# Two-layer encoder on eight cores: the grouped softmax steps of layer 1 placed between the matmuls of the differential value projection

## The chip, the cores and the metric

The kernel runs as one program on the 8 cores of one Trainium2 chip. The metric is device time in microseconds (us) of the slowest core; lower is better. The kernel before has a median of 867.8 us over 3 runs (867.2 to 869.0).

## What is computed

Two requests (a prompt of 256 tokens, a sample of 512) pass through two encoder layers with shared weights, all in float32. In each layer one input projection makes the queries, keys and values of two head groups: grouped-query attention (8 query heads, 2 key and value heads, axial rotary positions, normalised queries and keys), and differential attention (4 heads, each the difference of two softmax maps over one value of width 128).

```python
def encoder_layer(x, ...):
    h = rms_norm(x, attn_norm, NORM_EPS)
    q_g, k_g, v_g, q_d, k_d, v_d = jnp.split(h @ w_in, SPLITS, axis=-1)
    q_g, k_g = axial(rms_norm(q_g)), axial(rms_norm(k_g))      # 8 heads, 2 heads of 64
    o_g = softmax(q_g k_g^T / 8) v_g                            # grouped
    q_d, k_d = apply_rope(q_d), apply_rope(k_d)                 # 4 heads x 2 maps
    p = softmax(s1) - lam * softmax(s2)                         # differential
    o_d = rms_norm(p @ v_d, diff_sub_norm) * (1 - lambda_init)
    x = x + concat([o_g, o_d]) @ w_out
    gate, up = jnp.split(rms_norm(x, ffn_norm) @ w_gate_up, 2, axis=-1)
    return x + (silu(gate) * up) @ w_down
```

A last RMS norm follows. The model width is 1024, the input projection has 2304 columns, the feed-forward width is 2816.

## The kernel before

**Sharing.** Each core holds 512 tokens as four row tiles of 128 (the prompt's cores hold its two tiles twice), computes layer 0 for all four, and in layer 1 the keys and values of all four but the queries, the output projection and the feed-forward of its own tile alone (`NQ = (4, 1)`). No core waits for another.

**Products.** Every float32 product is three matmuls of halves (high by high, low by high, high by low: L1368 to L1370 for a projection unit, that is one chunk of weights by one row tile; L1460 for scores, twice three). Weights stream from HBM in chunks of 512 KB. SP issues a load into a raw slot (`load_weights`, L505) as soon as the chunk that had the slot is split; ACT writes the high half (`high`, L652), DVE the low half (`low`, L934), three chunks ahead of PE in the projections and five in the feed-forward (`split_beside`). The tables `STREAM`, `RAW_SLOT` and `RAW_BEFORE` fix the order and the slots. There are 6 raw slots; from the chunk out(1, 0, 3) on there are 17: three in the space of `x`, six in that of `hT` (open once the last value unit of layer 1 is projected, `proj_done`), two in `stage` (open once the last value is split, `v2_done`).

**Layer 1.** `ITEMS[1]` is its order: two chunks of the grouped keys and values (KV), then four rounds of one chunk each of the grouped queries (Q), the differential keys (DK) and the differential queries (DQ), then four chunks of the differential values (DV), each of them by four row tiles: 16 units. `transpose_rotated` (L1412) brings rotated queries and keys into columns, `copy_qkT` (ACT) and `heads_low` (DVE, L986) split them. Then eight attention steps follow: the grouped pairs e = 0 to 3 and the differential heads e = 4 to 7 (`attention_step` on PE, ACT and DVE). A grouped step is: scores, `row_max` (DVE, L1123), `exp` (ACT, L748), transposes of the probabilities (L1465), their high half (ACT, L753) and low half (DVE `probT_low`, L1144), the product with the values (L1473, 20 matmuls for a head), `take_product` (DVE, L1165). A differential step has in addition `combine` (DVE, L1128 to L1139), `take_output` (ACT, L769), a scaling of the output by its norm on POOL (L596), a transpose of the mix (PE, L1528), and `mixT_high` and `mixT_low` (ACT L760, DVE L1157). The values' remainders are split in three parts (`value_rest` L1064, `second_part` L734, `third_part` L1070) inside the steps. The output projection (8 chunks), the feed-forward (44 chunks of gate and up in six groups, 22 of down) and the last norm end the program. From the first diff step on, each of the engines runs its own list in program order, and waits on semaphores only.

**Start.** The gain vector of the first norm is spread over the partitions by a matmul (L1708), copied to SBUF by DVE (L1245), and used for the first rows (`normed_row`, L950). PE transposes the rows (L1395), ACT and DVE split the transposed rows (`transposed_high`, `transposed_low`, L979); between them stands the split of the first weight chunk.

## Time and profile before

| | us | share of the span |
|---|---|---|
| median of 3 runs | 867.8 | |
| the profiled execution | 867.4 | |
| its span (slowest core; the others 860.6 to 864.9) | 865.6 | 100% |
| PE busy | 830.3 | 96% |
| PE weight loads, beside it | 684.0 | 79% |
| DVE busy | 526.3 | 61% |
| ACT busy | 404.8 | 47% |
| POOL busy | 90.3 | 10% |
| PE's share of the chain that ended last | | 80% |

The span is the time from the first to the last instruction on the slowest core; 1.8 us of the execution's own time lie around it. The busy time of an engine counts work and not waiting, and the granted clock of TensorE is full in nearly all of the span's slices. In the span's last fifth the DMA share is 1.0 for long, and 0.1 to 0.5 in most of the stretch before.

### The profile page before, as it was taken

How to read it: one execution, taken by the hardware profiler on the slowest of the kernel's cores; microseconds unless marked ns; L12 is line 12 of the kernel's file. 1: busy time of each engine (PE TensorE's matmuls, PEld its weight loads, DVE VectorE, ACT ScalarE, POOL GpSimd, SP SyncE). 2: the span in 40 equal slices, each digit the busy share in tenths (PEclk: the TensorE clock that was granted, in tenths of full speed). 3: DMA queues.
4: the chain of work that ended last, by engine and by line, in shares of the span. 5: the costliest groups of instructions: out<-in, count | busy, mean ns of one | idle time of the engine just before them, and what ended most of it. 6: DMA issues, size and time to landing. Idle time of an engine off the chain costs nothing.

```text
span 865.6 us, 12586 instructions; the slowest of 8 cores (860.6 to 865.6 us)
## 1 busy us (share of the span) xinstructions
PE 830.3 (96%) x5046; PEld 684.0 (79%) x5046; DVE 526.3 (61%) x754; ACT 404.8 (47%) x714; POOL 90.3 (10%) x154
## 2 busy tenths in 40 slices
PE   6899999998999999999999999999999998799996
PEld 5787887866788988888888888888888786678885
DVE  5657569899744644334334334334268598799995
ACT  5443439888732522213213213213145538688873
POOL 2133002137311000000000000000011000300000
PEclk9999999999999999999999999999999999999999
DMA  8833330000042543333333333323115725799991
GB/s 214 245 98 99 96 89 11 3 2 2 1 98 73 121 148 98 98 97 98 98 98 98 97 98 98 97 98 98 49 50 148 209 57 147 222 304 316 323 315 53
DMA packets 85580, 102.99 MB, mean 119 GB/s; under 512 B 3473, under 2 KB 53009, under 8 KB 85522
## 3 DMA queue, kind: packets, MB, share of 16 engines
q1 hardware_dynamic: 84944, 100.09, 40.1%
q0 software_dynamic: 576, 2.10, 0.9%
q8 instruction: 40, 0.66, 0.3%
q14 instruction: 18, 0.15, 0.1%
q10 hardware_dynamic: 2, 0.00, 0.0%
HBM read 101.65 MB, written 0.52 MB: 118 GB/s over the span
## 4 chain that ended last, share of the span: by engine, by line
PE 80%; DVE 11%; DMA 2%; ACT 2%; issue 2%; SPq 1%; POOL 1%; DVEq 0%; POOLq 0%; ACTq 0%
PE bank L1368 14%; PE bank L1370 14%; PE bank L1369 14%; PE bank L1617 9%; PE bank L1619 9%; PE bank L1618 9%; PE bank L1473 3%; DVE neg_max L1123 2%; DMA w_raw<-in_w_in 2%; PE bank L1465 2%; DVE probT L1144 2%; DVE w_lo L934 2%; PE bank L1460 2%; DVE stage L1139 1%; PE bank L1412 1%
## 5 line engine op out<-in xcount | busy, mean ns | idle before, releaser
L652 ACT ACTIVATE w_hi<-w_raw 128x1024 fp32r<-128x1024 f32 x161 | 168.7, 1059 | 308.5 <-PE bank L1619 149.9
L934 DVE TENSOR_TENSOR w_lo<-w_raw,w_hi 128x1024 fp32r<-128x1024 f32 x161 | 194.6, 1224 | 159.5 <-ACT w_hi L652 157.4
L1368 PE MATMUL bank<-w_hi,hT 128*128 128x512 f32 (+1 forms) x448 | 172.4, 385 | 3.9 <-DVE hT L979 2.0
L1370 PE MATMUL bank<-w_hi,hT 128*128 128x512 f32 (+1 forms) x448 | 167.9, 375 | 0.0
L1369 PE MATMUL bank<-w_lo,hT 128*128 128x512 f32 (+1 forms) x448 | 167.9, 375 | 0.0
L1617 PE MATMUL bank<-hT,w_hi 128*128 128x512 f32 (+1 forms) x368 | 140.0, 381 | 0.1
L1618 PE MATMUL bank<-hT,w_hi 128*128 128x512 f32 (+1 forms) x368 | 139.8, 380 | 0.0
L1619 PE MATMUL bank<-hT,w_lo 128*128 128x512 f32 (+1 forms) x368 | 139.8, 380 | 0.0
L1368 PEld LDWEIGHTS bank<-w_hi,hT 128*128 128x128 f32 x448 | 85.8, 192 | 19.5 <-DVE hT L979 3.0
L1370 PEld LDWEIGHTS bank<-w_hi,hT 128*128 128x128 f32 x448 | 85.7, 191 | 15.2
L1369 PEld LDWEIGHTS bank<-w_lo,hT 128*128 128x128 f32 x448 | 85.9, 192 | 13.4
L1368 PE MATMUL bank<-w_hi,actT_hi 128*128 128x512 f32 x220 | 85.9, 391 | 0.2 <-DVE actT_lo L1225 0.2
L1370 PE MATMUL bank<-w_hi,actT_lo 128*128 128x512 f32 x220 | 85.6, 389 | 0.0
L1369 PE MATMUL bank<-w_lo,actT_hi 128*128 128x512 f32 x220 | 85.6, 389 | 0.0
L1617 PEld LDWEIGHTS bank<-hT,w_hi 128*128 128x128 f32 x368 | 69.2, 188 | 13.3 <-DVE hT L979 0.4
L1618 PEld LDWEIGHTS bank<-hT,w_hi 128*128 128x128 f32 x368 | 69.2, 188 | 13.1
L1619 PEld LDWEIGHTS bank<-hT,w_lo 128*128 128x128 f32 x368 | 69.2, 188 | 13.1
L1473 PEld LDWEIGHTS bank<-v,probT 128*128 128x128 f16 x1200 | 50.1, 98 | 16.8 <-issue 8.9
L1473 PE MATMUL bank<-v,probT 128*128 128x64 bf16 (+1 forms) x1200 | 55.8, 202 | 5.9 <-DVE probT L1144 4.1
L1238 DVE TENSOR_TENSOR x<-x,bank 128x512 f32<-128x512 f32 x48 | 32.7, 686 | 44.7 <-PE bank L1370 44.7
L748 ACT ACTIVATE stage<-bank,neg_max 128x512 f32<-128x512 f32 x80 | 54.3, 688 | 8.9 <-DVE neg_max L1123 8.8
L1123 DVE TENSOR_REDUCE neg_max<-bank 128x2 f32<-128x1024 f32 x40 | 48.4, 1214 | 0.9 <-PE bank L1460 0.9
(119 smaller groups left out, 932.8 us busy)
## 6 DMA issues: line engine op xcount, KB each, us to landing
w_raw<-in_w_gate_up SPq DMA_DIRECT2D x75, 512.0 KB, 6.3
w_raw<-in_w_down SPq DMA_DIRECT2D x37, 512.0 KB, 5.5
w_raw<-in_w_in SPq DMA_DIRECT2D x36, 512.0 KB, 5.0
w_raw<-in_w_out SPq DMA_DIRECT2D x13, 512.0 KB, 4.5
stage<-in_w_gate_up SPq DMA_DIRECT2D x7, 512.0 KB, 7.2
x<-in_w_gate_up SPq DMA_DIRECT2D x6, 512.0 KB, 9.8
x<-in_w_down SPq DMA_DIRECT2D x6, 512.0 KB, 10.1
x<-in_x_seq SPq DMA_DIRECT2D x4, 512.0 KB, 7.4
```

Source lines behind the costliest of these rows:

```text
L652: act.activation(w_hi[SPLIT_SLOT[n]][:, :], w_raw[RAW_SLOT[n]], ACT.Copy).then_inc(w_hi_done.sem, 1)
L748: act.activation(prob[:, b, h, :], bank[:, 2 * b + h, :], ACT.Exp, bias=neg_max[:, b, h:h + 1], accum_out=row_sum[:, e % ROWS, h:h + 1]).t ...
L934: dve.tensor_tensor(w_lo[s][:, :], w_raw[RAW_SLOT[n]], w_hi[s][:, :].bitcast(F32), ALU.subtract).then_inc(w_lo_done.sem, 1)
L1123: dve.tensor_reduce(neg_max[:, b, :], bank[:, 2 * b:2 * b + 2, :], AX.X, ALU.max, negate=True).then_inc(max_done.sem, 1)
L1238: dve.tensor_tensor(xs, xs, bank[:, down_bank(g, c, t), :], ALU.add).then_inc(down_added.sem, 1)
L1368: pe.matmul(out, a_hi, b_hi, start=first, stop=False)
L1369: pe.matmul(out, a_hi, b_lo, start=False, stop=False)
L1370: return pe.matmul(out, a_lo, b_hi, start=False, stop=last)
L1473: last = pe.matmul(out, probT[:, b, a, k, :], v[i][:, k, vcol:vcol + width], start=(k, a, i) == terms[0], stop=(k, a, i) == terms[-1])
L1617: pe.matmul(o, hi[:, k, :], a_hi, start=k == 0, stop=False)
L1618: pe.matmul(o, hi[:, k, :], a_lo, start=False, stop=False)
L1619: last = pe.matmul(o, lo[:, k, :], a_hi, start=False, stop=k == KT - 1)
```

## The change

Layer 1's order becomes KV, then Q, DQ, DK for chunks 0 and 1, then Q2, DQ2, Q3, DQ3, DK2, DK3. With that the grouped queries and the first keys are ready ahead of the values. The 16 value units are then not run chunk by chunk, but row tile by row tile, by a new function `steps_beside_values` on PE, ACT and DVE, which puts the four grouped steps between them: scores of step e+1, rotation of the keys of tile e, probabilities of step e, one value unit, the product of step e, the first probabilities of step e+1, two value units. The grouped steps now have one pair of score banks, one bank for transposed probabilities and one output bank, and a buffer of their own for probabilities (`stage[6:8]`); the four grouped mixes are transposed together in the first differential step. The scores of e = 4 and 5 and their `combine` come before that step. The splits of three chunks of the output projection, out(1, 0, 0) to out(1, 0, 2), move from the value projection into the differential steps e = 4, 5, 6. The raw slots of `x` open eight chunks into layer 1, slots go to the one that was free the longest, and out(1, 0, 3) has a slot in `hT` where it had one in `x`. At the start, DVE's copy of the gain falls away (the norm reads the gain from its PSUM banks), and the split of the first transposed rows comes before that of the first weight chunk.

```diff
+    ITEMS[1] += [(G_Q, _c, [], _kv[2:] if _c == 3 else [], []), (G_DQ, _c, [], [], [])]
+    if _c < 2:
+        ITEMS[1] += [(G_DK, _c, _kv[2 * _c:2 * _c + 2], [], _kv[:2] if _c == 1 else [])]
+ITEMS[1] += [(G_DK, 2, [(G_DQ, 0)], [], []), (G_DK, 3, [], [(G_Q, 0)], [])]
+ITEMS[1] += [(G_DV, _c, [_dk[_c]], [], []) for _c in range(4)]
...
+MORE_X = AT["in", 1, G_Q, 2]
+    _open = list(range(RAW)) + (EXTRA_X if _n >= MORE_X else []) + (EXTRA_HT + EXTRA_STAGE if _n >= MORE_RAW else [])
...
@@ attention_step of ACT
                 elif e < steps(l):
                     probT_high(l, e, 0, e % 2, map_scale[:, l:l + 1])
+                    if e == first_diff and l:
+                        second_part(l, G_DV, T - 1)
                     if e + 2 < steps(l):
                         for h in range(2):
                             exp(l, e + 2, h)
+                    if l and e < first_diff + 3:
+                        split_beside("in", l, G_DV, e - first_diff + 1)
...
@@ start of ACT, and likewise of DVE
+                    transposed_high(0, 0, 0)
                     high(0)
-                    transposed_high(0, 0, 0)
...
@@ start of DVE
-                    for c in range(2):
-                        dve.wait_ge(first_gain_spread.sem, c + 1)
-                        dve.tensor_copy(gain[:, 0, c * COLS:(c + 1) * COLS],
-                                        bank[:, c, :]).then_inc(first_gain_done.sem, 1)
...
@@ attention_step of DVE
                     if e < steps(l):
                         probT_low(l, e, 0, e % 2, map_scale[:, l:l + 1])
+                    if e == first_diff and l:
+                        third_part(l, G_DV, 3)
+                    if l and e < first_diff + 3:
+                        split_beside("in", l, G_DV, e - first_diff + 1)
...
@@ DVE
+            def steps_beside_values():
+                heads_low(l, G_DQ, 0)
+                split_beside("in", l, G_DV, 0)
+                row_max(l, 0)
+                rotate(l, G_DK, 0)
+                inverse_sums(l, 0)
+                probT_low(l, 0, 0, 0, P_SCALE)
+                for e in range(last):
+                    row_max(l, e + 1)
+                    heads_low(l, G_DK, e)
+                    probT_low(l, e, 1, 1, P_SCALE)
+                    rotate(l, G_DK, e + 1)
+                    take_product(l, e)
+                    inverse_sums(l, e + 1)
+                    probT_low(l, e + 1, 0, 0, P_SCALE)
+                    if e < 2:
+                        value_rest(l, G_DV, e)
+                    if e:
+                        third_part(l, G_DV, e - 1)
...
+                combine(l, last + 1)
+                combine(l, last + 2)
+                value_rest(l, G_DV, 3)
...
@@ PE
+            def steps_beside_values():
+                slots = [(c, t) for t in range(T) for c in range(4)]
...
+                for e in range(last + 1):
+                    if e < last:
+                        scores(l, e + 1)
+                    if e:
+                        output_gone(l, e - 1)
+                    transpose_rotated(l, G_DK, e)
+                    pe.wait_ge(exp_done.sem, exp_done.at(l, 2 * e + 1))
+                    pe.wait_ge(pT_lo[0].sem, pT_lo[0].at(l, e))
+                    transpose_prob(l, e, 1, 1)
+                    project_values(1)
+                    if e == last:
+                        pe.wait_ge(*rotated_gone(l, ROTATED[l][G_DK, T - 1]))
+                        scores(l, last + 1)
+                    grouped_product(l, e, 0)
+                    grouped_product(l, e, 1)
+                    if e < last:
+                        first_probabilities(e + 1)
+                    project_values(2)
+                scores(l, last + 2)
+                project_values(1)
```

PE's list, the grouped steps of layer 1: before, after the last value unit.

```order
L1370 MATMUL bank<-w_hi,hT 128x512
L1465 MATMUL bank<-ident,stage 128x128 x4
L1460 MATMUL bank<-k_hi,q_hi 128x512 x2
L1460 MATMUL bank<-k_lo,q_hi 128x512 x2
L1460 MATMUL bank<-k_hi,q_lo 128x512 x2
L1465 MATMUL bank<-ident,stage 128x128 x4
L1473 MATMUL bank<-v,probT 128x64 x20
L1465 MATMUL bank<-ident,stage 128x128 x4
L1460 MATMUL bank<-k_hi,q_hi 128x512 x2
L1460 MATMUL bank<-k_lo,q_hi 128x512 x2
```

PE's list, a grouped step of the change (its lines 1474 to 1476 are a value unit's matmuls, 1518 the rotation's transposes, 1573 scores, 1578 the probabilities' transposes, 1586 the products):

```order
L1573 MATMUL bank<-k_hi,q_hi 128x512 x2
L1573 MATMUL bank<-k_lo,q_hi 128x512 x2
L1573 MATMUL bank<-k_hi,q_lo 128x512 x2
L1518 MATMUL bank<-ident,stage 128x128 x4
L1578 MATMUL bank<-ident,stage 128x128 x4
L1474 MATMUL bank<-w_hi,hT 128x512
L1475 MATMUL bank<-w_lo,hT 128x512
L1476 MATMUL bank<-w_hi,hT 128x512
L1474 MATMUL bank<-w_hi,hT 128x512
L1475 MATMUL bank<-w_lo,hT 128x512
L1476 MATMUL bank<-w_hi,hT 128x512
L1586 MATMUL bank<-v,probT 128x64 x40
L1578 MATMUL bank<-ident,stage 128x128 x4
```

The step's product, its transposes and its scores now stand with value units between them (a unit is two groups of three such matmuls).

DVE's list, the differential steps of layer 1 from the first `row_max` in them, before:

```order
L1123 TENSOR_REDUCE neg_max<-bank 128x2
L1128 RECIPROCAL inv_sum<-row_sum 128x2
L1136 SCALAR_TENSOR_TENSOR ratio<-row_sum,lam_dif,inv_sum 128x1
L1139 SCALAR_TENSOR_TENSOR stage<-stage,ratio 128x512
L1155 TENSOR_TENSOR hT<-bank,hT 128x128
L1144 SCALAR_TENSOR_TENSOR probT<-bank,map_scale,probT 128x512
L1123 TENSOR_REDUCE neg_max<-bank 128x2
L1128 RECIPROCAL inv_sum<-row_sum 128x2
L1136 SCALAR_TENSOR_TENSOR ratio<-row_sum,lam_dif,inv_sum 128x1
L1139 SCALAR_TENSOR_TENSOR stage<-stage,ratio 128x512
L1155 TENSOR_TENSOR hT<-bank,hT 128x128
L1144 SCALAR_TENSOR_TENSOR probT<-bank,map_scale,probT 128x512
```

and of the change (1004 is the low half of a weight chunk, 1196 `row_max`, 1201 to 1212 `combine`, 1217 `probT_low`, 1226 `mixT_low`, 1135 `value_rest`, 1141 `third_part`):

```order
L1135 TENSOR_TENSOR stage<-bank,v 128x512
L1196 TENSOR_REDUCE neg_max<-bank 128x2
L1226 TENSOR_TENSOR hT<-bank,hT 128x512
L1217 SCALAR_TENSOR_TENSOR probT<-bank,map_scale,probT 128x512
L1141 TENSOR_TENSOR v<-stage,v 128x512
L1004 TENSOR_TENSOR w_lo<-x,w_hi 128x1024
L1196 TENSOR_REDUCE neg_max<-bank 128x2
L1201 RECIPROCAL inv_sum<-row_sum 128x2
L1209 SCALAR_TENSOR_TENSOR ratio<-row_sum,lam_dif,inv_sum 128x1
L1212 SCALAR_TENSOR_TENSOR stage<-stage,ratio 128x512
L1217 SCALAR_TENSOR_TENSOR probT<-bank,map_scale,probT 128x512
L1004 TENSOR_TENSOR w_lo<-x,w_hi 128x1024
```

A low half of weights now stands behind each of the first three `probT_low`, the first step's `value_rest` and `third_part` are there, and the four grouped `mixT_low` are one.

DVE's list, the program's start, before and of the change (1021 is `normed_row`, 1050 `transposed_low`, 1004 the low half of the first chunk):

```order
L1245 COPY gain<-bank 128x512 x2
L950 SCALAR_TENSOR_TENSOR stage<-x,rstd,gain 128x1024 x2
L934 TENSOR_TENSOR w_lo<-w_raw,w_hi 128x1024
L979 TENSOR_TENSOR hT<-bank,hT 128x512 x2
```

```order
L1021 SCALAR_TENSOR_TENSOR stage<-x,rstd,bank 128x1024 x2
L1050 TENSOR_TENSOR hT<-bank,hT 128x512 x2
L1004 TENSOR_TENSOR w_lo<-w_raw,w_hi 128x1024
```

The two copies are gone, and the transposed rows are split ahead of the weight chunk.

## Rows read from the trace of the kernel before

**Rows 1.** Windows: length, busy by engine (instructions), granted clock, DMA share, GB/s.

```profile
692.00:719.00 27.00, 26.81 (x135) 21.57 (x134) 24.88 (x39) 11.53 (x18) 0.00 (x0) 1.00 0.19 52
...
719.00:736.00 17.00, 14.37 (x226) 10.99 (x225) 14.93 (x30) 14.97 (x39) 0.00 (x0) 1.00 0.65 187
...
736.00:753.00 17.00, 12.27 (x121) 9.96 (x121) 11.72 (x24) 10.68 (x35) 6.97 (x12) 0.98 0.83 240
```

**Rows 2.** PE's timeline, value projection: start us, us, line, operation, count.

```profile
657.62 0.40 PE L1368 MATMUL bank<-w_hi,hT 128*128 128x512 f32 x1
...
680.55 0.39 PE L1370 MATMUL bank<-w_hi,hT 128*128 128x512 f32 x1
...
713.16 1.04 PE L1412 MATMUL bank<-ident,stage 128*128 128x128 f32 x8
...
713.95 0.47 PE L1368 MATMUL bank<-w_hi,hT 128*128 128x512 f32 x1
...
718.63 0.39 PE L1370 MATMUL bank<-w_hi,hT 128*128 128x512 f32 x1
```

**Rows 3.** PE's timeline, one grouped step of layer 1.

```profile
722.66 0.63 PE L1465 MATMUL bank<-ident,stage 128*128 128x128 f32 x4
...
723.22 0.50 PE L1460 MATMUL bank<-k_hi,q_hi 64*128 64x512 f32 x2
...
724.12 0.76 PE L1473 MATMUL bank<-v,probT 128*128 128x64 bf16 x20
...
724.71 0.63 PE L1465 MATMUL bank<-ident,stage 128*128 128x128 f32 x4
```

**Rows 4.** DVE's timeline, differential steps of layer 1 (in brackets: idle before, releaser).

```profile
735.01 0.15 DVE L1128 RECIPROCAL inv_sum<-row_sum 128x2 f32<-128x2 f32 x1
...
736.33 0.68 DVE L1070 TENSOR_TENSOR v<-stage,v 128x512 bf16<-128x512 f32 x1
...
746.63 0.35 DVE L1157 SCALAR_TENSOR_TENSOR hT<-bank,sub_gain,hT 128x128 fp32r<-128x128 f32 x1 [1.64 <-ACT hT L760]
...
747.39 0.75 DVE L1144 SCALAR_TENSOR_TENSOR probT<-bank,map_scale,probT 128x512 f16<-128x512 f32 x1 [0.41 <-ACT probT L753]
...
749.29 1.23 DVE L934 TENSOR_TENSOR w_lo<-x,w_hi 128x1024 fp32r<-128x1024 f32 x1 [1.16 <-ACT w_hi L652]
...
750.44 0.35 DVE L1157 SCALAR_TENSOR_TENSOR hT<-bank,sub_gain,hT 128x128 fp32r<-128x128 f32 x1
```

**Rows 5.** POOL's timeline, end of the differential steps.

```profile
749.23 1.69 POOL L596 TENSOR_SCALAR mix<-mix,orstd 128x128 f32<-128x128 f32 x1
...
751.81 0.60 POOL L596 TENSOR_SCALAR mix<-mix,orstd 128x128 f32<-128x128 f32 x1
```

**Rows 6.** PE's timeline, output projection and the last weight chunk.

```profile
752.60 0.77 PE L1368 MATMUL bank<-w_hi,hT 128*128 128x512 f32 x1
...
857.03 0.39 PE L1368 MATMUL bank<-w_hi,actT_hi 128*128 128x512 f32 x1
```

**Rows 7.** SP's timeline, weight loads that wait for stage buffers.

```profile
737.03 0.88 SPq L505 DMA_DIRECT2D stage<-in_w_gate_up  x2
```

**Rows 8.** Windows of the weight stream (columns as in Rows 1).

```profile
738.00:754.00 16.00, 11.48 (x112) 9.65 (x112) 10.07 (x22) 10.66 (x33) 6.97 (x12) 0.95 0.94 278
...
755.00:757.00 2.00, 2.00 (x9) 1.58 (x8) 1.99 (x3) 1.30 (x2) 0.00 (x0) 0.78 0.11 10
...
765.00:845.00 80.00, 79.81 (x366) 65.87 (x365) 74.77 (x69) 65.36 (x69) 1.17 (x2) 1.00 1.00 318
...
805.00:815.00 10.00, 10.00 (x46) 8.29 (x45) 9.46 (x9) 7.91 (x8) 0.00 (x0) 1.00 1.01 339
...
846.00:848.00 2.00, 1.46 (x13) 1.26 (x12) 2.00 (x3) 0.49 (x2) 0.00 (x0) 1.00 0.17 66
```

**Rows 9.** ACT's and PE's timeline, fifth weight chunk of the program.

```profile
33.73 1.06 ACT L652 ACTIVATE w_hi<-w_raw 128x1024 fp32r<-128x1024 f32 x1 [5.81 <-DMA w_raw<-in_w_in]
...
35.45 0.62 PE L1368 MATMUL bank<-w_hi,hT 128*128 128x512 f32 x1 [1.87 <-ACT stage L727]
```

More of the change, by code:

```diff
@@ L188, in steps, with beside, score_bank, prob_bank @@
     return PAIRS * NQ[l]
+FIRST_DIFF = [GQ * _n for _n in NQ]
+BEFORE_STEPS = len(ITEMS[1]) - 4
+def beside(l, e):
+    return l == 1 and e < FIRST_DIFF[1]
+def score_bank(l, e):
+    return 0 if beside(l, e) else 2 * (e % 2)
+def prob_bank(l, e, b):
+    return 2 if beside(l, e) else 4 + b
+def output_bank(l, e):
+    return 3 if beside(l, e) else 6 + e % 2
 def mixed_at(l, e):
-    for p in range(PAIRS):
+    if l and e <= FIRST_DIFF[l]:
+        return GQ - 1 if e == FIRST_DIFF[l] else None
+    for p in range(GQ if l else 0, PAIRS):
         if (p + 1) * NQ[l] - 1 + (2 if p < GQ else 3) == e:
@@ L1188, in attention_step @@
                 else:
-                    if e == T:
-                        third_part(l, G_DV, e - 1)
                     if e + 2 < steps(l):
                         row_max(l, e + 2)
-                    if e + 1 < steps(l):
+                    if e + 1 < steps(l) and not (l and e == first_diff):
                         combine(l, e + 1)
@@ L1257, in _ @@
                     lambdas()
-                for g, c, rotated, before, behind in ITEMS[l]:
+                for g, c, rotated, before, behind in ITEMS[l][:BEFORE_STEPS if l else None]:
                     split_beside("in", l, g, c)
+                    if l and (g, c) == (G_DQ, KT // PROJ[G_DQ][2] - 1):
+                        head_scale(l, G_Q, 0)
                     for u in before if l else []:
@@ L1269, in _ @@
                     if c == KT // PROJ[g][2] - 1:
-                        early = 2 * l if g == G_DV else 0
-                        for t in range(early):
-                            value_rest(l, g, t)
                         if g == G_DV:
@@ L1459, in scores @@
                         own = slice(h * HD, (h + 1) * HD)
-                        last = pe.matmul(bank[:, 2 * b + h, :], q[own, :], k[own, :], start=i == 0, stop=i == 2)
+                        last = pe.matmul(bank[:, b + h, :], q[own, :], k[own, :], start=i == 0, stop=i == 2)
                 last.then_inc(scores_done.sem, 1)
@@ L1508, in diff_product @@
                 p = e // NQ[l]
-                output_gone(l, e - 2)
+                if not beside(l, e - 2):
+                    output_gone(l, e - 2)
                 mixT_gone(l, e)
@@ L1523, in transpose_mix @@
                     pe.wait_ge(mix_diff.sem, mix_diff.at(l, last_step - GQ * nq))
+                if l and p < GQ:
+                    values_gone(l, 2 + e % 2)
+                    for i in range(GQ):
+                        last = pe.transpose(bank[:, BANK_T + e % 2, i * P:(i + 1) * P], mix_of(l, i), ident[:, :])
+                    last.then_inc(mix_tr.sem, GQ)
+                    return
                 output_gone(l, min(e - 2, steps(l) - 1))
@@ L1707, in _ @@
             for c in range(2):
[L1708 removed]
+                pe.matmul(bank[:, 4 + c, :], ones, first_gain[:, c * COLS:(c + 1) * COLS], start=True,
                           stop=True).then_inc(first_gain_spread.sem, 1)
@@ L1725, in _ @@
                             transpose_rows(l, 0, t + 2)
-                for g, c, _, before, behind in ITEMS[l]:
+                for g, c, _, before, behind in ITEMS[l][:BEFORE_STEPS if l else None]:
                     if l and g == G_KV:
                         continue
-                    late = l > 0 and g == G_DV and c == 3
-                    for u in before if not late else []:
+                    for u in before:
                         transpose_rotated(l, *u)
@@ L1736, in _ @@
                             rows_ready(l, t)
-                        if late and t == 2:
-                            for u in before:
-                                transpose_rotated(l, *u)
-                        if g == G_DV and c == 3 and t == 2 + late:
+                        if g == G_DV and c == 3 and t == 2:
                             pe.wait_ge(*rotated_gone(l, len(ROTATED[l]) - 1))
@@ L1751, in _ @@
                         transpose_rotated(l, *u)
-                for e in range(steps(l) + 1):
+                if l:
+                    steps_beside_values()
+                for e in range(FIRST_DIFF[1] if l else 0, steps(l) + 1):
                     attention_step(l, e)
```

181 lines of the change are left out of this document (128 added, 53 removed).

## The prediction

> **What bounds the kernel now.** I read the profile in this order: the table of busy shares, the chain that ended last, then the windows of layer 1's attention, then the timelines in them, and at the end the weight stream.
>
> PE is busy for 96% of the span and holds 80% of the chain. So a gain needs either fewer matmuls or fewer gaps, and the change has as many matmuls as before. The gaps are in one place. While the differential values are projected, PE is busy for 26.8 of 27.0 us; in the next 34 us, the eight attention steps, it is busy for 14.4 of 17.0 and 12.3 of 17.0 [rows 1]. About 7.4 us of PE's time are lost there, and there alone is something for this change to win. DVE says why: in the grouped steps it is busy for 14.9 of 17.0 us, in the differential ones for 11.7, the rest of it waits inside chains between engines. The reader should also see that DVE is not free before: 24.9 of 27.0 us [rows 1].
>
> The second thing to see is the weight stream. Loads from HBM run at a DMA share of 1.00 and 318 GB/s through the whole feed-forward, and stop by about 846.4 (66 GB/s for 2 us is 0.13 MB, 0.4 us at that pace) [rows 8]. PE uses the last chunk from 857.03 [rows 6]. The stream is behind PE's need by little, so a later stream can turn into the bound.
>
> **The sum, part by part.** It is made against the profiled execution, 867.4 us with a span of 865.6; the median of the runs is 867.8, so 0.4 is added at the end. A measurement of this kernel can tell about 0.2% (1.7 us) from no change.
>
> *Start.* Two copies of 0.7 us and one weight split go out from in front of the first transposed rows; the row chain can begin some 1.7 us earlier. But PE later stops for 1.87 us, until 35.45, behind ACT, which had waited 5.81 us for the fifth weight chunk, landed at 33.73 [rows 9]. The load of that chunk waits for no split. What the row chain gains is lost there. I take 0; the bounds are -1.7 (the load comes earlier by as much, because others ahead of it do) and +0.3 (the first weight chunk is split later by one pair of transposed rows).
>
> *End of the value projection.* I price the new PE list from 657.62, the first wide matmul of layer 1. Seventeen units last from there to 680.78, so 1.362 us each [rows 2], and 40 units (8 of queries, 16 of keys, 16 of values) 54.5 us. Between them now stand six pairs of scores at 0.90 (723.22 to 724.12), eight sets of four probability transposes at 0.5 (0.56 from start to start, with a switch in it), eight products at 0.59 [rows 3], 32 rotation transposes at 0.10 (eight took 0.79) and some 20 switches between kinds of work at 0.08 (0.47 against 0.39 us) [rows 2]. Sum: 54.5 + 5.4 + 4.0 + 4.7 + 3.2 + 1.6 = 73.4, so the last value unit ends at 731.0; with half a us for hand-overs between engines, 731.5. Per grouped step PE has three or four units, one pair of scores, two sets of transposes, two products and four rotations, about 7.9 us. DVE has two `probT_low`, `row_max`, a rotation, the low half of a key and the value parts, about 6.7 us by the same kind of rows (0.6 to 0.66 for 512 columns [rows 4]). It fits under PE, with 1.2 us to spare. Before, the last unit ended at 719.0 [rows 2], and `combine` of the first differential step began at 735.01 [rows 4]; now it begins at about 731.3. **Gain: 3.7 us.**
>
> *Differential steps.* Here DVE sets the pace. From that `combine` to the end of the last `probT_low` (747.39 and 0.66, so 748.05) it takes 13.0 us, of which 1.64 and 0.41 are waits for ACT [rows 4]. The change puts into this stretch three low halves of weights, at 1.15 us each (749.29 to 750.44), and the fourth tile's `value_rest`, priced as its `third_part` at 0.6 (736.33) [rows 4]. One wide `mixT_low` for two narrow ones costs 0.2 more, `take_product` (0.2) leaves the stretch. That is 3.45 + 0.6 + 0.2 - 0.2 = 4.05. Of the waits about 0.45 is used up by the added work, the rest stays, since ACT has the three high halves to do as well (1.06 each [rows 9]). So +3.6: 731.3 + 13.0 + 3.6 = 747.9 against 748.05. **The 3.7 us are given back here.** The bounds are +0 (all three splits fall into waits) and +4.1 (no wait is filled).
>
> *Behind them.* The last output is scaled by POOL, transposed, split, and the output projection starts at 752.60 [rows 6]. The same chain stays. But one scaling in it took 1.69 us beside DVE's weight split of 749.29, another 0.60 alone [rows 5]. With fewer weight splits outstanding at that place I take -0.35. The page "SBUF — State Buffer" of the Trainium skill, section "Who interferes with whom", says why the two may meet: DVE and GpSimd arbitrate for one pair of ports, an exclusive lock that the loser waits for. The trace agrees, 1.69 against 0.60 us. By that rule the moved splits can hold POOL's scalings of the earlier heads, one by 1.1 us (1.69 less 0.60); if that lay on the chain, the time would be 868.0 by it. The sum leaves it out: the 1.64 us that DVE waits before 746.63 [rows 4] would take up one late scaling of an earlier head.
>
> *Weight stream.* The six slots in `hT` still open with the last value unit: at 719.0 before, at 731.5 now. By then the change has 21 of layer 1's 92 chunks loaded, so 71 follow, without a pause: 512 KB at 318 GB/s are 1.65 us [rows 8], 117.2 us in all. The start costs something: eight loads were issued from 737.03 [rows 7] and took until about 754, where eight times 1.65 is 13.2; so about 3.3 more [rows 8]. The last byte lands at 731.5 + 3.3 + 117.2 = 852.0, six us later than now. Needed: 857.03 less the 0.5 of the gain, less 2.5 for the two splits and their hand-overs, so 854.0. Two us are left, and the cost is 0. Bounds: 0 and +2.9 (second rival).
>
> Sum: 0 - 3.7 + 3.6 - 0.35 + 0 = -0.45 against 867.4, so about 866.9; made against the median the same sum gives 867.3. I keep **866.9**, no change that a measurement can tell.
>
> **Rivals.**
>
> *Faster: the moved splits cost DVE nothing.* For it speaks that DVE waits for 1.64 us before 746.63, and that each split waits on ACT alone, not on PE. Against it: in the first two steps DVE shows no waits to fill. If all three fell into waits, the 3.45 us stay won. The need for the last chunk is then 850.5, and the stream has to be at 339 GB/s, as it was from 805 to 815 [rows 8], which lands it at 844.6. Time: 866.9 - 3.5 = 863.4. With the stream at 318 it is 865.0, still faster. Chance 0.24.
>
> *Slower: the stream becomes the bound.* The 62 chunks loaded from 737.03 on were through at 846.4 [rows 7, 8], 1.764 us each with all pauses. At that pace 71 chunks from 731.5 end at 856.8, 2.8 us after the need, and the time is 866.9 + 2.8 = 869.7. The point from which it decides is (854.0 - 734.8) / 71 = 1.68 us a chunk. Against it: a part of that mean are pauses with another reason, as from 755 to 757 (a share of 0.11, 10 GB/s [rows 8]), when a slot in `x` waited for a split of the output projection; in the change such a split comes earlier and the queue is full then. For it: the margin between 1.65 and 1.68 is thin. The page "HBM Reference" of the Trainium skill, section "Specifications (TRN2)", gives about 358 GB/s for a core when both cores of a pair stream; by it a chunk takes an estimated 1.46 us and this rival could not be. The trace, with eight cores streaming, shows 318, and the measurement decides. Chance 0.18.
>
> *Slower: the grouped steps do not fit under the value units.* Chains between engines (scores, maximum, exponential, transposes, both halves, product) run over less than one step now. If each step loses 0.8 us, the loss is 3.2: 870.1. In its favour are the tight single banks; against it the two or three value units between each pair of links. Chance 0.08.
>
> *Faster: the start is not hidden.* If the loads move with the splits, -1.7: 865.2. Chance 0.10. That the change does nothing to the order is excluded by the lists.
>
> **How the numbers follow.** The forecast, no change, has 0.40. Faster: 0.24 + 0.10 = 0.34. Slower: 0.18 + 0.08 = 0.26. The range goes from the first rival's 863.4 to just over the slow ones, 870.3. The forecast's own range is 866.1 to 869.5, and cases on both sides hold the rest.
>
> **What would show it.** In the changed profile: no gap over 0.5 us in PE between 657 and 731, and the last value unit ends near 731.5 (wrong: after 733 the third rival holds). DVE's `combine` of the first differential step near 731.3, the last `probT_low` near 747.9, the three weight splits busy and without waits before them (wrong: if it ends before 746, the first rival). The first matmul of the output projection near 752. A continuous DMA share of 1.0 from about 735 to 852, and no wait of ACT on a weight load near the end (wrong: a wait for DMA before one of the last `w_hi`, second rival). PE's first wait of the program still near 33 to 35, behind a load. A time under 863.4 or over 870.3 would say that a stretch outside these has changed.

## The result and the profile after

The change is slower: the ratio to the kernel before is 1.0081, with a 95% interval of 1.0055 to 1.0108. Its profiled execution has a span of 874.8 us on the slowest core, where the kernel before had 865.6: 9.2 us more. These are two single executions; over many, the ratio amounts to some 7 us. The forecast was 866.9 with a range up to 870.3.

Head and DMA line of the page of the changed kernel:

```profile
span 874.8 us, 12582 instructions; the slowest of 8 cores (864.0 to 874.8 us)
...
PE 834.0 (95%) x5046; PEld 685.3 (78%) x5046; DVE 525.1 (60%) x749; ACT 405.1 (46%) x711; POOL 93.1 (11%) x154
...
DMA  8833230000031733323323323324037003999990
```

PE is busy for 834.0 us, 3.7 more than before with the same 5046 matmuls, and its share falls to 95%. The DMA line is full in five of the last six slices.

Spans and mean granted clock of five of the cores:

```profile
core 0: 865.5 us, clock 0.996
...
core 3: 865.6 us, clock 0.991
...
core 5: 874.2 us, clock 0.991
core 6: 874.8 us, clock 0.989
core 7: 864.0 us, clock 0.997
```

The cores part into two groups, near 865 and near 874 us. What parts them is in the trace of the slowest, core 6. Its windows (columns as in rows 1):

```profile
692.00:733.00 41.00, 40.98 (x353) 31.40 (x354) 29.92 (x54) 21.33 (x44) 0.00 (x0) 1.00 0.01 1
733.00:754.00 21.00, 14.43 (x129) 11.14 (x127) 16.37 (x26) 15.39 (x42) 8.04 (x12) 0.91 0.84 260
765.00:845.00 80.00, 79.01 (x356) 65.05 (x357) 71.94 (x68) 62.40 (x67) 1.21 (x2) 1.00 0.99 319
848.00:854.00 6.00, 0.06 (x1) 0.00 (x0) 4.01 (x5) 3.17 (x3) 0.00 (x0) 0.88 0.83 335
854.00:868.00 14.00, 13.87 (x65) 12.44 (x66) 7.09 (x9) 4.55 (x7) 0.00 (x0) 0.81 0.01 4
```

First, what the change set out to do is there: from 692 to 733 PE is busy for 40.98 of 41.00 us, with all grouped steps in it, where before 7.4 us were lost in 34 [rows 1]. The differential steps follow with 14.4 of 21.0 us. The weight stream then runs at the pace of before (319 against 318 GB/s [rows 8]). But it runs for longer: from 848 to 854 it still moves 335 GB/s, and in this time PE stands still (0.06 us of 6). Before, it had ended by 846.4 [rows 8]. And in the 14 us after that, with no DMA to wait for, the granted clock is 0.81 on average.

PE's timeline on core 6: the first wide matmul, the end of the last value unit, the first differential product, the first matmul of the output projection after the last transpose of the mix, and the transposes of the fifth feed-forward group:

```profile
658.11 0.40 PE L1474 MATMUL bank<-w_hi,hT 128*128 128x512 f32 x1
...
732.48 0.39 PE L1476 MATMUL bank<-w_hi,hT 128*128 128x512 f32 x1
...
738.96 1.40 PE L1586 MATMUL bank<-v,probT 128*128 128x128 bf16 x20 [2.70 <-DVE v L1141]
...
753.90 0.77 PE L1474 MATMUL bank<-w_hi,hT 128*128 128x512 f32 x1
...
854.13 1.12 PE L1850 MATMUL bank<-ident,gated 128*128 128x128 f32 x4 [6.08 <-DVE gated L1330]
854.90 0.56 PE L1474 MATMUL bank<-w_hi,hT 128*128 128x256 f32 x1
```

The last transposes waited 6.08 us for DVE's gated product. Before, the same transposes waited 0.54:

```profile
847.27 0.66 PE L1677 MATMUL bank<-ident,gated 128*128 128x128 f32 x4 [0.54 <-DVE gated L1220]
```

This wait parts the cores: it is 5.06 to 6.90 us on the five late ones and 0.99 to 1.99 on the three early ones. From 733 to 765 us the early cores' loads moved at 310 to 328 GB/s, those of the late ones at 278 to 305; why they differ is not shown.

With these rows the 9.2 us add up. The first wide matmul is at 658.11 and not 657.62 [rows 2]: 0.5. From there to the output projection it takes 95.79 (753.90), before 94.98 (752.60 [rows 6]): 0.8. The wait before the transposes is 5.5 longer. From those transposes to the end of the last matmul it takes 14.3 us (868.45) where it took 12.0 (859.24): 2.35, the price of the lower clock: up to 859.3 the matmuls of 256 columns follow each other every 0.21 us, where it was 0.12 before, and from 859.85 on both kernels take 8.6 us to the end. Together 9.2.

Why DVE's product was late, from the chain that ended last on core 6 (start, length, what):

```profile
840.13 10.94 DMA x<-in_w_down
851.10 1.06 ACT w_hi L691
...
853.33 0.76 DVE gated L1330
854.13 1.12 PE bank L1850 x4
```

and on DVE's timeline, with the rows that answer to rows 4:

```profile
732.47 0.15 DVE L1201 RECIPROCAL inv_sum<-row_sum 128x2 f32<-128x2 f32 x1
...
739.46 1.23 DVE L1004 TENSOR_TENSOR w_lo<-x,w_hi 128x1024 fp32r<-128x1024 f32 x1 [0.60 <-ACT w_hi L691]
...
748.68 0.75 DVE L1217 SCALAR_TENSOR_TENSOR probT<-bank,map_scale,probT 128x512 f16<-128x512 f32 x1
750.59 1.23 DVE L1004 TENSOR_TENSOR w_lo<-w_raw,w_hi 128x1024 fp32r<-128x1024 f32 x1 [1.16 <-ACT w_hi L691]
...
852.19 1.23 DVE L1004 TENSOR_TENSOR w_lo<-x,w_hi 128x1024 fp32r<-128x1024 f32 x1 [1.41 <-ACT w_hi L691]
853.33 0.74 DVE L1330 SCALAR_TENSOR_TENSOR gated<-bank,rstd,silu 128x512 f32<-128x512 f32 x1
```

The gated product at 853.33 was in DVE's list behind the low half of a weight chunk (852.19), that behind ACT's high half (851.10), and that behind a load which SP issued at 840.13 and which took 10.94 us. This is the chunk of row_down 17, the fifth from the end of the stream. It is not needed by PE for another group of matmuls; only the order of the lists ties the gated product to it.

### The profile page after: what moved, and what is told of

The parts are those of the page before. It is cut to its first block, busy times and chain, and to the rows that moved or that the text cites. A ratio compares the mean times of both kernels' runs of the same rounds, so it can differ in the third digit from the quotient of the medians.

```text
span 874.8 us, 12582 instructions; the slowest of 8 cores (864.0 to 874.8 us)
## 1 busy us (share of the span) xinstructions
PE 834.0 (95%) x5046; PEld 685.3 (78%) x5046; DVE 525.1 (60%) x749; ACT 405.1 (46%) x711; POOL 93.1 (11%) x154
## 4 chain that ended last, share of the span: by engine, by line
PE 75%; DVE 11%; DMA 5%; ACT 2%; issue 2%; POOL 2%; SPq 1%; DVEq 0%; POOLq 0%; ACTq 0%
PE bank L1474 13%; PE bank L1475 13%; PE bank L1476 13%; PE bank L1790 9%; PE bank L1791 9%; PE bank L1792 9%; PE bank L1586 3%; DMA w_raw<-in_w_in 3%; DVE neg_max L1196 2%; DVE w_lo L1004 2%; PE bank L1578 2%; PE bank L1573 2%; DMA stage<-in_w_down 2%; DVE probT L1217 1%; DMA x<-in_w_down 1%
## 5 line engine op out<-in xcount | busy, mean ns | idle before, releaser
L691 ACT ACTIVATE w_hi<-w_raw 128x1024 fp32r<-128x1024 f32 x158 | 165.3, 1058 | 301.7 <-PE bank L1792 149.9
L1004 DVE TENSOR_TENSOR w_lo<-w_raw,w_hi 128x1024 fp32r<-128x1024 f32 x158 | 191.5, 1224 | 165.3 <-ACT w_hi L691 164.0
L1474 PE MATMUL bank<-w_hi,hT 128*128 128x512 f32 (+1 forms) x448 | 174.8, 390 | 6.6 <-ACT stage L766 3.7
L1476 PE MATMUL bank<-w_hi,hT 128*128 128x512 f32 (+1 forms) x448 | 169.1, 377 | 0.0
L1474 PEld LDWEIGHTS bank<-w_hi,hT 128*128 128x128 f32 x448 | 87.0, 194 | 22.7 <-ACT stage L766 4.2
L1476 PEld LDWEIGHTS bank<-w_hi,hT 128*128 128x128 f32 x448 | 86.7, 194 | 15.5
L786 ACT ACTIVATE stage<-bank,neg_max 128x512 f32<-128x512 f32 x80 | 54.2, 687 | 14.5 <-DVE neg_max L1196 14.4
```

The source lines that it names most:

```text
L691: act.activation(w_hi[SPLIT_SLOT[n]][:, :], w_raw[RAW_SLOT[n]], ACT.Copy).then_inc(w_hi_done.sem, 1)
L786: act.activation(prob_of(l, e)[:, h, :], bank[:, score_bank(l, e) + h, :], ACT.Exp, bias=neg_max[:, e % 2, h:h + 1], accum_out=row_sum[:, ...
L1004: dve.tensor_tensor(w_lo[s][:, :], w_raw[RAW_SLOT[n]], w_hi[s][:, :].bitcast(F32), ALU.subtract).then_inc(w_lo_done.sem, 1)
L1474: pe.matmul(out, a_hi, b_hi, start=first, stop=False)
L1476: return pe.matmul(out, a_lo, b_hi, start=False, stop=last)
```

## The experiments

Two theories stood against each other at first. S: the weight stream comes too late for the last splits. A: the loss lies in the attention steps, where PE now waits 2.70 us for the last value part. Ratios are to the kernel before, with 95% intervals.

### Opening the slots in hT tile by tile

In the change the value units go by row tile, so most of `hT` is free long before the last unit. The edit:

```diff
                 elif s in EXTRA_HT:
-                    sp.wait_ge(proj_done.sem, proj_done.at(1, len(UNITS[1]) - 1))
+                    sp.wait_ge(proj_done.sem, proj_done.at(1, UNIT[1][G_DV, 1 + (s - EXTRA_HT[0]) // 2]))
```

> The change, with one wait altered: a raw slot in hT opens when the value units of its own row tile are done (slots 9 and 10 with tile 1, 11 and 12 with tile 2, 13 and 14 with tile 3), not with the last unit of all. Four loads of 512 KB then start 13 to 27 us earlier. Theory S (the weight stream is the bound: 71 chunks from the end of the value projection, too late for the splits of the last chunks, behind which PE waits 5 to 7 us and then runs at half clock): the last byte lands about 6.6 us earlier, PE's wait in the last feed-forward groups falls under 1 us, the time is 867 to 869. Theory A (the loss lies in the attention steps, with their 2.7 us wait for the last value part): nothing changes there, the time stays at 874 to 877.

Measured: 1.0002 (0.9978 to 1.0025). The loss of the change is gone, with the attention steps untouched (the last mix transpose begins 95.66 us after the first wide matmul, in the change 95.67). Windows of its core 6:

```profile
840.00:844.00 4.00, 4.00 (x19) 3.33 (x18) 3.73 (x4) 3.11 (x4) 0.00 (x0) 1.00 0.99 326
844.00:848.00 4.00, 4.00 (x30) 3.62 (x28) 3.73 (x4) 3.06 (x3) 0.00 (x0) 1.00 0.65 225
848.00:854.00 6.00, 5.74 (x40) 5.30 (x40) 5.41 (x6) 4.01 (x6) 0.00 (x0) 1.00 0.00 1
```

The stream ends before 848, some 7 us earlier, and PE no longer stands still. On seven cores no wait over 0.5 us is left at the end, on one 1.1. Theory S holds, A does not account for the loss.

### A shorter stream

```diff
-                sp.dma_start(w_raw[s].rearrange("p (k c) -> p k c", k=src.shape[1]),
-                             src).then_inc(w_loaded[s].sem, 16)
+                dst = w_raw[s].rearrange("p (k c) -> p k c", k=src.shape[1])
+                if STREAM[n] in [(kind, 0, i) for kind in ("wide_gate", "wide_up") for i in (2, 3)]:
+                    dst, src = dst[:, 0:1, 0:128], src[:, 0:1, 0:128]
+                sp.dma_start(dst, src).then_inc(w_loaded[s].sem, 16)
```

> The change, with four loads of the first feed-forward group (the later halves of gate and up) cut to an eighth of their columns (64 KB for 512 KB), so four chunks hold old weights in part; all instructions of the engines stay. The stream after them is 4 x 7/8 x 1.65 = 5.8 us shorter and nothing else differs. Theory S: PE's wait near the end goes, 867 to 869.5. Theory A: 874 to 877.

Measured: 0.9984 (0.9942 to 1.0026). No core waits over 0.5 us at the end. Nothing but bytes was taken away, so it is the bytes.

### Late slots in the kernel before

The same cause, put into the kernel before without any part of the change:

```diff
                 elif s in EXTRA_HT:
-                    sp.wait_ge(proj_done.sem, proj_done.at(1, len(UNITS[1]) - 1))
+                    sp.wait_ge(v2_done.sem, v2_done.at(1, len(VALUED[1]) - 1))
```

> The kernel before, with one wait altered: the six raw slots in hT open with the last value's split (about 736), like those in stage, not with the last value unit (719). No other part of the change is in it. 68 chunks then follow where 62 did. Theory S: the last byte lands near 736.3 + 3.3 + 68 x 1.65 = 851.8 and not at 846.4, the gated product of the fifth feed-forward group waits behind a split for its load, PE waits 2 to 6 us in the last groups and runs at half clock after the longer waits: 870 to 876. Theory A (attention steps of the change): no part of them is here, within 1 us of the kernel before.

Measured: 1.0069 (1.0036 to 1.0102). Its slowest core has the same wait at the same place (PE's timeline):

```profile
850.98 1.11 PE L1677 MATMUL bank<-ident,gated 128*128 128x128 f32 x4 [5.15 <-DVE gated L1220]
```

Six loads held back are enough for most of the loss. They are held back for longer than in the change, from 719 to about 736.

### The gated product ahead of the late split

```diff
                         for i, chunk in enumerate(wide_chunks(q)):
+                            ahead = q == len(WIDE) - 1
+                            if ahead and i == 0:
+                                gate_up(l, q - 1, (q - 1) % 2, WIDE[q - 1][1])
+                                act1_low(q - 1)
                             split_beside(*chunk)
...
-                            if q and i == 0:
+                            if q and i == 0 and not ahead:
```

(DVE; on ACT `act1_high` moves alike.)

> The change, with the last feed-forward group's order altered on DVE and ACT: the gated product of the group before and the split of its transposes stand ahead of the splits of row_down chunk 17 and later ones, not behind the first of them. The stream is as late as in the change. Theory S in the form that the lateness bites only because the gated product is queued behind a split that waits for a load: the wait of 6 us falls to at most 2, the clock stays at full, 867 to 870. If PE needs the late chunks themselves as early, it falls by under 2 us, 873 to 875. Theory A: 874 to 877.

Measured: 1.0056 (1.0031 to 1.0080), above the span of the theory, within that of its alternative, and below the change. But the alternative also had the wait fall by under 2 us, and it fell by 3.9. PE's timeline on the slowest core, and the window between its two rows:

```profile
850.43 0.66 PE L1857 MATMUL bank<-ident,gated 128*128 128x128 f32 x4 [2.21 <-DVE gated L1333]
...
858.92 0.44 PE L1857 MATMUL bank<-ident,gated 128*128 128x128 f32 x2 [0.86 <-DVE gated L1333]
```

```profile
850.40:859.00 8.60, 7.71 (x47) 6.64 (x48) 6.85 (x7) 5.70 (x7) 0.00 (x0) 1.00 0.20 81
```

The wait before the transposes falls to 2.21. What is left of it has the old cause one chunk earlier, as DVE's timeline on this core shows:

```profile
848.49 1.23 DVE L1007 TENSOR_TENSOR w_lo<-x,w_hi 128x1024 fp32r<-128x1024 f32 x1 [0.36 <-ACT w_hi L691]
849.64 0.74 DVE L1333 SCALAR_TENSOR_TENSOR gated<-bank,rstd,silu 128x512 f32<-128x512 f32 x1
```

The product now stands behind the low half of row_down 16, whose load took from 837.02 to 847.38. The second wait, 0.86, before the next group's product, belongs to the new order and not to the late stream: with the slots opened tile by tile and this same order (the control below) all eight cores have it. No core of this run waits 0.4 us or more for a chunk itself at the end. So the rows do not show that PE wants the late chunks as early. On three of the four late cores the clock stays at 1.00; on the fourth, core 2, after a wait of 2.60 us, it is 0.80 from 849.5 to 858.

From the first wide matmul to the end of the last one it takes 205.2 to 205.8 us on this kernel's four late cores, 209.4 to 211.0 on the late cores of the change, about 202 in the tile-by-tile kernel. By these times the place of this one product makes up more than half of the loss (its wait, and the clock that fell after it), by the ratios about a third; the profiled execution was one of this kernel's quickest. Most of the rest, by the rows, is the product's place behind the chunk before.

### Fewer loads in flight

When the load that the wait hangs on landed, at 851.10, the stream still had to move 209 GB/s for 3.9 us, 0.8 MB (window of core 6 of the change):

```profile
851.10:855.00 3.90, 0.87 (x5) 0.87 (x5) 2.81 (x3) 2.11 (x2) 0.00 (x0) 0.69 0.51 209
```

Four chunks of 0.52 MB stood behind it, so more than half of their bytes had come already. Had the loads landed one after the other, it would have been there 3 to 4 us earlier by an estimate (1.3 MB at 335 GB/s). Tried:

```diff
+                if n >= CHUNKS - 12:
+                    m = n - 3
+                    sp.wait_ge(w_loaded[RAW_SLOT[m]].sem, 16 * (RAW_TURN[m] + 1))
                 src = source(STREAM[n])
```

> The change, with SP holding back each of the last 12 loads until the load three ahead of it has landed, so that at most three are in flight. The bytes and their end stay about the same (854). In the change the load that PE's long wait hangs on took 10.9 us, as it shared the DMA engines with those behind it. Theory L (loads in flight land together, so the needed one is 3 to 4 us later than its turn): it lands near 848, PE's wait falls from 6 to 2 or 3 us, the time to 869 to 873. If the turn does not matter, or fewer loads in flight cost bandwidth: 875 to 878.

Measured: 1.0078 (1.0040 to 1.0115), as slow as the change. The window 825 to 850 of core 6, here and in the change:

```profile
825.00:850.00 25.00, 21.74 (x109) 18.12 (x107) 18.88 (x17) 15.79 (x16) 0.00 (x0) 1.00 0.90 289
```

```profile
825.00:850.00 25.00, 23.05 (x115) 19.35 (x113) 19.22 (x18) 16.26 (x17) 0.00 (x0) 1.00 1.00 323
```

With three loads in flight the stream runs at 289 and not 323 GB/s, a loss of 34 x 25 = 0.85 MB. Whatever the turn was worth can have gone there. Whether the order of landing matters by itself stays open.

### The start alone, in the kernel before

```diff
-                    normed_row(0, 0, 1)
-                    low(0)
-                    transposed_low(0, 0, 0)
+                    normed_row(0, 0, 1)
+                    transposed_low(0, 0, 0)
+                    low(0)
```

(with the likewise order on ACT, and the gain read from PSUM.)

> The kernel before with the new start alone (gain read from PSUM, first transposed rows split ahead of the first weight chunk). My forecast's step: the start is hidden behind the load of the fifth weight chunk, no change within 1 us of the kernel before. Theory B (the new start brings the late entry into layer 1, at 657.5 to 658.1, that five of eight cores show after the change and one showed before): slower by 0.5 to 2.5. The opposite rival: faster by 1 to 1.7.

Measured: 0.9999 (0.9957 to 1.0041). The first wide matmul comes at 655.8 on the mean of the eight cores, before at 655.4. The cores differ in this moment in both, by 3.8 us before (653.9 to 657.6) and by 4.5 with the new start.

### What gives the 3 us back in the differential steps

The runs in this part and the next all have the slots opened tile by tile. The low halves of the three moved chunks cut to 8 of 1024 columns:

```diff
+                some = slice(0, 8 if STREAM[n] in [("out", 1, 0, i) for i in range(3)] else 1024)
-                dve.tensor_tensor(w_lo[s][:, :], w_raw[RAW_SLOT[n]], w_hi[s][:, :].bitcast(F32),
+                dve.tensor_tensor(w_lo[s][:, some], w_raw[RAW_SLOT[n]][:, some], w_hi[s][:, some].bitcast(F32),
```

> The change with the hT slots opened tile by tile, and the low halves of the three output chunks that the change moved into the differential steps made for 8 of 1024 columns (the rest keeps old values, a part of the computation is left out). My forecast priced them at 3.45 us of DVE time in those steps, of which 0.45 fell into waits, so 3.0: the output projection starts 3 us earlier than with the whole lows, and the time is 865 to 867. If they are hidden (the faster rival), no change against the tile-by-tile kernel, 868 to 870.

Measured: 1.0027 (1.0013 to 1.0041). The last mix transpose comes 94.5 us after the first wide matmul, 1.1 earlier, not 3; and the gain is eaten at the end, where four cores wait 1.2 to 3.2 us for the stream, since PE comes earlier and the loads don't.

Both halves cut, with the gated product ahead of the late split, and its control without the cut:

```diff
-                act.activation(w_hi[SPLIT_SLOT[n]][:, :], w_raw[RAW_SLOT[n]], ACT.Copy).then_inc(w_hi_done.sem, 1)
+                act.activation(w_hi[SPLIT_SLOT[n]][:, some], w_raw[RAW_SLOT[n]][:, some],
+                               ACT.Copy).then_inc(w_hi_done.sem, 1)
```

> The change with the hT slots opened tile by tile and the gated product ahead of the late splits in the last group (so that a late stream bites less), and both halves, ACT's and DVE's, of the three output chunks that the change moved into the differential steps made for 8 of 1024 columns (a part of the computation is left out). From the first wide matmul to the last mix transpose it took 95.7 us in the tile-by-tile kernel and 94.5 with the low halves alone cut. If the high halves, which stand in ACT's list ahead of the probabilities, are the other part of the price, this falls to 92.5 to 93.5 and the time to 865 to 867. If something else gives the 3 us back, it stays at 94 to 95 and the time at 867 to 869.

> The change with the hT slots opened tile by tile and the gated product ahead of the late splits in the last group. Control for the two others of this call: 867 to 869.5, within 1 us of the tile-by-tile kernel, since that one has at most 1.1 us of waits left at the end.

Measured: 0.9985 (0.9933 to 1.0036), and the control 1.0000 (0.9963 to 1.0037). The last mix transpose is at 94.5 on seven cores, as with the lows alone cut. On the eighth, core 3, it is at 92.94. PE's timeline on core 0, one of the seven, and the window around it:

```profile
738.67 1.50 PE L1596 MATMUL bank<-v,probT 128*128 128x128 bf16 x20 [2.70 <-DVE v L1147]
...
743.25 1.28 PE L1596 MATMUL bank<-v,probT 128*128 128x128 bf16 x20
...
752.36 0.33 PE L1663 MATMUL bank<-ident,mix 128*128 128x128 f32 x1 [1.18 <-POOL mix L635]
```

```profile
735.00:745.00 10.00, 7.30 (x61) 5.99 (x58) 8.44 (x17) 6.79 (x24) 1.90 (x3) 0.83 0.62 198
```

and the same on core 3:

```profile
739.01 1.28 PE L1596 MATMUL bank<-v,probT 128*128 128x128 bf16 x20 [2.70 <-DVE v L1147]
...
742.00 1.28 PE L1596 MATMUL bank<-v,probT 128*128 128x128 bf16 x20
...
751.15 0.48 PE L1663 MATMUL bank<-ident,mix 128*128 128x128 f32 x1 [1.18 <-POOL mix L635]
```

```profile
735.00:745.00 10.00, 7.30 (x70) 5.93 (x69) 8.69 (x18) 7.40 (x26) 2.34 (x5) 1.00 0.66 195
```

Both waited 2.70 us for the last value. On core 0 the clock then fell (0.83 in the window), on core 3 it stayed at 1.00, and from the one product to the next it took 4.58 us there and 2.99 here (4.55 to 4.60 on all seven). But the clock alone is not what is left. With the lows alone cut, core 5 kept its clock as well, and its last mix transpose is at 94.45. Its window, and DVE's timeline in it:

```profile
735.00:745.00 10.00, 6.54 (x60) 5.12 (x61) 7.50 (x16) 8.47 (x24) 2.27 (x5) 1.00 0.75 249
```

```profile
738.06 0.17 DVE L1005 TENSOR_TENSOR w_lo<-x,w_hi 128x8 fp32r<-128x8 f32 x1 [0.61 <-ACT w_hi L691]
...
741.82 0.17 DVE L1005 TENSOR_TENSOR w_lo<-x,w_hi 128x8 fp32r<-128x8 f32 x1 [0.69 <-ACT w_hi L691]
```

There DVE waits for ACT's high halves, which core 3 above does not. So behind DVE's lows stand two more covers, and either of them holds the steps at 94.5: ACT's high halves, and PE at half clock after its wait. Without lows, without highs and at full clock the steps give 95.66 - 92.94 = 2.7 us, near the 3.0 that the forecast had put on the lows alone; this rests on one core each. With all halves in place the clock makes no difference: core 5 of the control kept 1.00 from 735 to 745 and is at 95.66, the others at 95.63 to 95.68.

The wait itself, shortened by putting the value's third part ahead of the row maximum of step 6:

```diff
-                    if e + 2 < steps(l):
+                    if e + 2 < steps(l) and not (l and e == first_diff):
                         row_max(l, e + 2)
...
                         third_part(l, G_DV, 3)
+                        row_max(l, e + 2)
```

> The change with the hT slots opened tile by tile, and DVE's third part of the last value ahead of the row maximum of step 6, not behind it: PE's 2.7 us wait for the last value in the first differential step becomes about 1.5. Theory D (DVE sets the pace of those steps): the output projection starts within 0.4 us of the tile-by-tile kernel, time within 1 us of it. Theory A in its remaining form (that wait is on the path): 1 us or more faster.

Measured: 1.0013 (0.9979 to 1.0047). PE's timeline:

```profile
735.87 1.28 PE L1587 MATMUL bank<-v,probT 128*128 128x128 bf16 x20 [1.57 <-DVE v L1141]
740.69 0.76 PE L1475 MATMUL bank<-w_hi,hT 128*128 128x512 f32 x1 [3.54 <-issue]
```

The first wait falls to 1.57, and PE then waits 3.54 before the output's first chunk. For it PE wants the exponentials of step 6 and then the chunk's low half, which DVE now begins at 739.37, after 2.46 us of waiting for ACT, and ACT's list has those exponentials ahead of it. The last mix transpose comes 97.5 us after the first wide matmul on six cores, 1.9 later. So the row maximum is on the path. What the value part's wait would be worth with the row maximum in its old place, this run cannot tell.

### The lows later

```diff
+                    for c in {first_diff + 2: (1,), first_diff + 3: (2, 3)}.get(e, ()) if l else ():
+                        split_beside("in", l, G_DV, c)
-                    if l and e < first_diff + 3:
-                        split_beside("in", l, G_DV, e - first_diff + 1)
```

(DVE; and PE's products with the first two chunks between the last mix transposes.)

> As the control, and the low halves of the three output chunks later in DVE's list: the first behind the low half of step 6's probabilities, the two others behind step 7's; PE's products with these chunks (2 x 1.4 us) stand between the last mix transposes, where PE waited 1.1 to 1.2 us each, and no longer in steps 6 and 7. If the lows' place is what gives 1 us or more of the steps back, the last mix transpose comes 1 to 2 us earlier and the time is 865.5 to 868. If PE's products then stand on the path instead, 868 to 870.

Measured: 1.0000 (0.9962 to 1.0037). From the first wide matmul to the last matmul's end it takes 201.6 us on five cores and 204.3 on three; in the control 202.5 to 203.1. On the three the granted clock is 0.54 to 0.59 from 737 to 752, on the five 0.89 to 0.93. A gain of 1 us on the five does not come through, as the slowest core sets the time.

## Why the prediction was wrong

**Start: right.** No change was forecast, and the start alone gives 0.9999, though its interval of 0.4% to both sides spans the bounds of -1.7 and +0.3. The mechanism is in PE's timeline of the change (core 6):

```profile
36.00 0.50 PE L1474 MATMUL bank<-w_hi,hT 128*128 128x512 f32 x1 [3.73 <-ACT stage L766]
```

The wait for ACT ends at 36.00, before at 35.45, but it is 3.73 us long and not 1.87 [rows 9]: what the start gains is lost in it, behind the same weight chunk, which landed at 34.28 and not 33.73.

**End of the value projection: right in kind, 0.7 us short.** Forecast were 73.9 us from the first wide matmul; all eight cores took 74.6. `combine` of the first differential step came 74.36 us after it (732.47), before 77.39 [rows 2, 4]: 3.0 won, not 3.7. The rival that the grouped steps would not fit fell: PE had no gaps there.

**Differential steps: right in size.** From `combine` to the end of the last `probT_low` it took 16.9 us (748.68 and 0.66), 3.8 more than before where 3.6 was forecast. That the lows alone are the price did not hold: cutting them gives 1.1 to 1.2 us, as ACT's high halves or PE's fallen clock then set the pace. Nor were the moved splits without waits before them: DVE waited 0.60 us for ACT ahead of the first (739.46) and 0.68 ahead of the second.

**Behind them: no gain.** I took 0.35 off, as POOL's scaling would no longer meet a weight split. It does:

```profile
750.53 1.69 POOL L635 TENSOR_SCALAR mix<-mix,orstd 128x128 f32<-128x128 f32 x1
...
753.12 0.61 POOL L635 TENSOR_SCALAR mix<-mix,orstd 128x128 f32<-128x128 f32 x1
```

1.69 us again, beside the split of 750.59, as in rows 5. From the last `probT_low` to the output projection it takes 4.56 us, before 4.55: 0 and not -0.35. The three terms together made +0.8 where -0.45 was forecast. By the Trainium skill's page "SBUF — State Buffer", section "Who interferes with whom", which the prediction had cited, a DVE instruction with two inputs in SBUF contends with a GpSimd instruction that reads SBUF. The trace agrees: 1.69 us beside DVE's two-input split, 0.61 alone.

**Weight stream: here the forecast failed.** The step was: "Needed: 857.03 less the 0.5 of the gain, less 2.5 for the two splits and their hand-overs, so 854.0. Two us are left, and the cost is 0." The byte count ahead of it was right. On core 6 the stream took about 121 us from the last value unit (732.7) to 854, where 120.5 was forecast; less 3.3 for its start that is 1.66 us a chunk, not yet the 1.68 from which the rival was to decide. The need was wrong. I asked when PE uses the last chunk. What PE wants first is the gated product of the fifth group, at 848.05 (854.13 less 6.08), and that stands in DVE's list behind the split of a chunk five places ahead of PE. Less the product (0.66), the low half (1.15) and the high half (1.06), that chunk had to land by 845.2; it landed at 851.1. It was six us late, where the forecast saw two us to spare. By the forecast's own end, 852.0, and 1.65 us a chunk it would have been there at 845.4, so there was nothing to spare even then. Of the rest about 2 us are the later end of the stream, and 3 to 4, by the estimate above, that this load landed only when over half of the bytes behind it had come; no run here shows this last part by itself.

**The price of the stream rival** was 2.8 us, with a chance of 0.18. Its place was right, but the wait was 5.5 us longer than before, and 2.35 came on top because the granted clock fell after it. Neither was in the sum.

**The faster rival** (lows at no cost) fell: without the lows the steps are 1.1 to 1.2 us shorter, and without both halves 2.7 on the core that kept its clock. The Trainium skill's page "HBM Reference", section "Specifications (TRN2)", gives about 358 GB/s a core when both cores of a pair stream, and by the estimate from it the stream could not have become the bound. This case does not agree: 318 to 320 GB/s from 765 to 845 with eight cores streaming.

## What to carry to other kernels

When a change moves the moment at which buffers come free, follow the loads that wait for them to the end of the program, and ask of each late load not when its data is multiplied, but what else stands behind its first reader in that engine's list. A split that runs five chunks ahead makes a load due five chunks early. And where work is reordered by row tile, let the buffers of each tile go when that tile is done: here one wait on another count gave the whole loss back.

## What was not expected of the hardware

After 6.08 us without a matmul, on core 6 of the change, the granted clock was at half level (1.2 GHz) first, 0.81 on the mean of the next 14 us. Shorter waits went both ways under one and the same list. With the gated product ahead, a wait of 2.60 us on core 2 was followed by 0.80 from 849.5 to 858, and one of 2.61 on core 6 by 1.00. In the change a wait of 1.83 us on core 3 was followed by half level from 846.7 to 850, and one of 1.99 on core 0 by the full level. In the differential steps, with both halves cut, a wait of 2.70 us was followed by the half level on seven cores and by the full one on the eighth. And loads that were in flight together moved side by side: one of them took 10.94 us, and by then over half of the bytes of the four behind it had come too.
